# Sample attention of a hybrid decoder step: value products on four column groups, and page numbers loaded ahead of the waits

## The chip, the cores and the metric

The kernel runs on one core of a Trainium2 chip. The core has five engines with a queue of instructions each: TensorE (PE; its weight loads are shown apart as PEld), VectorE (DVE), ScalarE (ACT), GpSimd (POOL) and SyncE (SP), and 16 DMA engines that move data between HBM and on-chip memory. Engines wait for each other through semaphores that are written out by hand. The metric is the device time of one execution, in microseconds (us); times are compared as medians of several executions.

## The reference

One inference step of a two-layer decoder for a prompt of 256 tokens and for 8 samples of 8 tokens each, with shared weights. Layer 0 mixes tokens with a state-space model (S5), layer 1 with sparse attention; each is followed by a gated feed-forward network. Before the attention, the cached rows of each sample (1024 tokens, in pages of 128 that a page table points to) are also compressed into blocks. For a sample, attention has three branches whose gated sum goes on:

```python
o_cmp, p_cmp = compressed_attention(q_plain, ctx['kc'], ctx['vc'], pos)
idx = select_blocks(p_cmp, pos, ctx['ks'].shape[2])
o_sel = selected_attention_blocked(q_rot, ctx['ks'], ctx['vs'], idx, pos, qblk)
o_win = window_attention(q_rot, ctx['wk'], ctx['wv'], pos, ctx['wpos'])
o = (gates[:, :, 0] * o_cmp.reshape(hs) + gates[:, :, 1] * o_sel.reshape(hs)
     + gates[:, :, 2] * o_win.reshape(hs))
```

There are 16 query heads and 4 key/value heads of 64 features, so each key/value head serves 4 query heads; with 8 tokens a sample has 4 x 4 x 8 = 128 query rows, 32 for each key/value head.

## The kernel before

The work runs in stages: modulation vectors and S5 state tables; sixteen "units" of the S5 scan, beside which the cached pages are compressed; a gated output product and the first feed-forward network; projections of keys, values and queries; prompt attention (8 jobs); sample attention (8 jobs, one for each sample); the output projection and the second feed-forward network.

**Weights and pages come through a ring of three 2 MB slots.** SP walks a fixed list of chunks (`stream`); a chunk may be loaded when the chunk three places before it has been used, which `chunk(name)` expresses as a wait on that chunk's semaphore ahead of its DMAs. For the samples the order is k0, k1, v0, k2, v1, k3, v2, k4 and so on. A K chunk (keys) or V chunk (values) holds 8 pages of 128 KB and 512 KB of the window cache. Even pages are issued by SP (`chunk`, L400), odd ones by POOL (`odd_pages`, L1331). A page's number is first read from the table into a register by `value_load` (L398 on SP), and this stands in `chunk` behind the wait and in front of that page's DMA. K of sample b+3 waits until the value products of sample b are done (`pv_mm`), V of sample b+2 until the scores of sample b+2 are done (`s_mm`).

**The compression units.** In unit u (L435 on), SP waits until the hidden product of unit u-2 is done (`hid_mm`), then reads a page number and issues that page's DMA eight times (L447) into one of two buffers, and then issues the weight chunks (`mod...`) for the next unit. Before unit 9 it loads the second set of compression weights (L441, 1 MB), as soon as the product of unit 7 has left them. On PE each unit is `inputs_of` (L667), `modulation` (L536), `hidden_part` (L685), a small product (L698 or L701) and on even units `outputs_of` (L715). DVE does rotation and scan (L1506, L1786, L1764, and L1759 which reads the product of L715).

**A sample job** j on PE, in the order in which it is written: scores of the next sample (L862: 12 products on 32 columns of the array with 512 moving columns, in four column groups, and 4 with 16 columns); transposes of this sample's probabilities in four groups of 4, 4, 4 and 2 (L914), each copied out of PSUM by ACT (L1258; the last by L1254 and L1255); between them `finished` of the sample before (L939), and the value products (L930). There are 14 chunks of probabilities (12 of 128 cached rows, one of 63 compressed rows, one of new rows). For each chunk the whole 128 x 128 block of transposed probabilities is the stationary operand and all four heads' values (256 columns) move through it, so that each query row gets the products with all four heads; only the diagonal blocks, each head's rows with its own 64 columns, are wanted. ACT copies these out (`diagonal`, L1274, four copies), and `finished` turns the result.

ACT runs one job's steps in this order: copy out transposes 1 and 2, `finished` of the sample before (L1284), exponentials of the next sample's first part (L1243), copy out transposes 3, exponentials of its second part, copy out transposes 4, diagonal. DVE adds masks, takes maxima and scales. Behind the last sample's transposes ACT makes three high parts of the output projection's weights (L1036) before its diagonal.

Of the kernel before, what the change touches and what calls it, by code (L numbers as in the profile page):

```python
# [16 lines left out]
P = 128  # L17
D, SEQ, DB, DS, PAST, PAGE = 1024, 256, 8, 8, 1024, 128
NH, KVH, GQA, HD = 16, 4, 4, 64
# [5 lines left out]
NPG = PAST // PAGE  # L25
# [26 lines left out]
def build_step(nc, dram):  # L52
# [8 lines left out]
    with ctx:  # L61
# [189 lines left out]
        VN = carve(256)  # L251
        OD = carve(P)
        XP = SC0[:, 0:1024].rearrange("p (h n) -> p h n", h=8)
# [141 lines left out]
        def _(sp):  # L395
            def page(i):

                return sp.value_load(pages[0:1, i:i + 1], min_val=0, max_val=dram["pool_v"].shape[0] - 1)  # L398

            def chunk(name):  # L400
                n = place[name]
                _, loads, _, _ = stream[n]
                if n >= RING:
                    _, _, used_by, used_at = stream[n - RING]
                    sp.wait_ge(S(used_by), used_at)
                for dst, src, pg in loads:
                    d = dst(ring[:, n % RING, :])
                    if pg is None:
                        sp.dma_start(d, src).then_inc(S(f"ring{n % RING}"), 16)
                    elif pg % 2 == 0:  # L410
                        s = dram[src][page(pg)]
                        if src == "pool_k":
                            s = s.rearrange("p (e n) -> p e n", e=2)
                        sp.dma_start(d, s).then_inc(S(f"ring{n % RING}"), 16)  # L414
# [22 lines left out]
            for u in range(units):  # L437
                e, b = u // DB, u % DB
                if u == DB + 1:
                    sp.wait_ge(S("hid_mm"), DB)  # L440
                    sp.dma_start(w1, dram["cmp_w1"][1].rearrange("p (l n) -> p l n", n=P)).then_inc(S("w1_in"), 16)  # L441
                if u == 1:
                    sp.wait_ge(S("bt_mm"), 4)
                elif u >= 2:
                    sp.wait_ge(S("hid_mm"), u - 1)
                for j in range(NPG):
                    sp.dma_start(XT[u % 2][:, 256 * j:256 * j + 256],  # L447
                                 dram["pool_cmp"][e][page(NPG * b + j)]).then_inc(S(f"xt{u % 2}_in"), 16)
                if u + 1 < units:
                    for j in mod_of_unit[u + 1]:  # L450
                        chunk(f"mod{j}")
# [36 lines left out]
        def _(pe):  # L488
# [428 lines left out]
            def values_group(j, n):  # L917
# [11 lines left out]
                for c in range(4 * n, min(4 * n + 4, len(ops))):  # L929
                    mm = pe.matmul(PS[:, 7, 0:256], ops[c][0], ops[c][1], start=(c == 0), stop=(c == len(ops) - 1))  # L930
                if n == 3:
                    mm.then_inc(S("pv_mm"), 1)

            def finished(j):

                pe.wait_ge(S("od"), KVH * (j - NPJ + 1))
                if j > NPJ:
                    pe.wait_ge(S("o_ev"), before(NOE, j))
                pe.transpose(PS[:, 4, 0:P], OD, ident).then_inc(S("fin_mm"), 1)  # L939

# [40 lines left out]
        def _(act):  # L981
# [285 lines left out]
            def diagonal(j):  # L1267
                act.wait_ge(S("pv_mm"), j + 1)
                if j == NPJ:
                    act.wait_ge(S("small_zero"), 4)  # L1270
                else:
                    act.wait_ge(S("fin_mm"), j - NPJ)
                for hd in range(KVH):
                    act.activation(OD[32 * hd:32 * hd + 32, HD * (hd % 2):HD * (hd % 2) + HD],  # L1274
                                   PS[32 * hd:32 * hd + 32, 7, HD * hd:HD * hd + HD], ACT.Copy).then_inc(S("od"), 1)

            def finished(j):
                a = jobs[j][1]
                act.wait_ge(S("fin_mm"), j - NPJ + 1)
                for hp in range(2):  # L1280
                    r = slice(64 * hp, 64 * hp + 64)
                    o = O[r, :, SEQ + DS * a:SEQ + DS * a + DS].rearrange("p (e g) q -> p e g q", e=2)
                    i = PS[r, 4, 0:P].rearrange("p (e f g q) -> p e f g q", e=2, f=2, g=GQA)[:, :, hp]
                    act.activation(o, i, ACT.Copy).then_inc(S("o_ev"), 1)  # L1284
# [44 lines left out]
        @block.gpsimd  # L1329
        def _(pool):  # L1330
            def odd_pages(name):  # L1331

                n = place[name]
                _, loads, _, _ = stream[n]
                _, _, used_by, used_at = stream[n - RING]
                pool.wait_ge(S(used_by), used_at)
                for dst, src, pg in loads:
                    if pg is not None and pg % 2 == 1:
                        s = dram[src][pool.value_load(pages[0:1, pg:pg + 1], min_val=0, max_val=dram["pool_v"].shape[0] - 1)]
                        if src == "pool_k":  # L1340
# [106 lines left out]
            pool.memset(NP, 0.0).then_inc(S("small_zero"), 1)  # L1447
            pool.memset(OD, 0.0).then_inc(S("small_zero"), 1)
            pool.wait_ge(S("qb_zero"), 2)
            pool.wait_ge(S("small_zero"), 4)  # L1450

# [37 lines left out]
        def _(dve):  # L1489
# [378 lines left out]
            def compressed_shift():  # L1868
                dve.wait_ge(S("c_mm"), 1)
                dve.wait_ge(S("small_zero"), 4)  # L1870
                cpsum = PS[:, 7, 0:DB * NC].rearrange("p (b n) -> p b n", b=DB)
# [304 lines left out]
```

## Time and profile before

| | |
|---|---|
| time, median of 3 runs | 1132.29 us (1129.13 to 1132.63) |
| profiled execution, its own time | 1136.02 us |
| its span in the trace | 1134.1 us |
| PE busy | 1039.2 us (92%) |
| DVE busy | 818.3 us (72%) |
| ACT busy | 554.9 us (49%) |
| chain that ended last | PE 66%, DVE 24%, ACT 4%, DMA 3%, SP's queue 2% |

The profile is one execution. Busy shares are averages over stages of different kinds; what bounds a stage is read from that stage. A group of matmuls has two entries for each product in fp32 (two passes). Of overlapping matmuls the distance from start to start says more than the duration.

### The profile page before, as it was taken

To read this page: it belongs to the slowest core of one execution; us is meant where nothing else is said; L and a number is where in the kernel's file an instruction comes from. 1 tells how busy PE (TensorE), PEld (TensorE's weight loads), DVE (VectorE), ACT (ScalarE), POOL (GpSimd) and SP (SyncE) were. 2 spreads that over 40 slices of the span, in tenths; PEclk is the share of its full clock that TensorE was granted. 3 is DMA by queue.
4 is the path that set the end of the run, shared out by engine and by line. 5 is a ranking of instruction groups with operands and counts; after the bars stand their busy time and mean duration, and the time that the engine had idled before them with its cause. 6 is when DMAs were issued, how large, how long until landed. Compare 5 with 4: busy or idle time off the path is not lost.

```text
span 1134.1 us, 19596 instructions
## 1 busy us (share of the span) xinstructions
PE 1039.2 (92%) x7072; PEld 744.8 (66%) x7072; DVE 818.3 (72%) x1278; ACT 554.9 (49%) x1129; POOL 276.1 (24%) x411
## 2 busy tenths in 40 slices
PE   3599979997899999999899998899989899999995
PEld 1266646664567877777667775556667677877774
DVE  6899998997678888744764559766454788788444
ACT  3222112112757766754462437854446476776541
POOL 4268676760011211100100122024400111121000
PEclk9799989998999999999999989999999999999998
DMA  8959776888524444245422520038883034443431
GB/s 352 411 191 358 241 303 231 316 305 355 199 75 162 167 171 148 103 154 187 166 75 82 204 89 20 2 116 265 266 303 110 40 149 149 157 159 124 155 128 47
DMA packets 52530, 205.04 MB, mean 181 GB/s; under 512 B 7250, under 2 KB 36050, under 8 KB 41810
## 3 DMA queue, kind: packets, MB, share of 16 engines
q1 hardware_dynamic: 49362, 195.40, 47.2%
q0 software_dynamic: 3072, 8.39, 2.4%
q8 instruction: 56, 0.92, 0.3%
q14 instruction: 40, 0.33, 0.1%
HBM read 199.39 MB, written 4.38 MB: 180 GB/s over the span
## 4 chain that ended last, share of the span: by engine, by line
PE 66%; DVE 24%; ACT 4%; DMA 3%; SPq 2%; issue 2%; DVEq 0%; ACTq 0%
PE PS L495 17%; PE PS L504 17%; PE PS L507 16%; DVE space L1506 8%; DVE wk_sb L1506 4%; PE PS L685 4%; DVE space L1786 3%; PE PS L930 3%; PE PS L547 2%; DVE rinv L1510 2%; DVE PS L1506 1%; SPq L414 1%; DVE conv_state L1506 1%; DMA space<-cmp_w 1%; DMA ring<-win_v 1%
## 5 line engine op out<-in xcount | busy, mean ns | idle before, releaser
L507 PE MATMUL PS<-space,ring 128*128 128x320 bf16 x1344 | 378.3, 299 | 0.0
L1506 DVE TENSOR_TENSOR lo<-ring,space_rounded 128x1024 bf16<-128x1024 f32 (+1 forms) x172 | 205.7, 1200 | 192.6 <-ACT space_rounded L1036 190.8
L495 PE MATMUL PS<-space_rounded 128*128 128x320 f32 x1344 | 291.1, 338 | 3.4 <-DVE space L1506 1.4
L1036 ACT ACTIVATE space_rounded<-ring 128x1024 fp32r<-128x1024 f32 (+1 forms) x172 | 176.8, 1033 | 200.9 <-PE PS L504 198.8
L495 PEld LDWEIGHTS PS<-space_rounded 128*128 128x128 f32 x1344 | 211.1, 189 | 23.3 <-DVE space L1506 6.4
L504 PE MATMUL PS<-space_rounded,lo 128*128 128x320 bf16 x704 | 207.0, 311 | 3.7 <-DVE lo L1506 3.7
L504 PE MATMUL PS<-wk_sb,lo 128*128 128x320 bf16 x640 | 176.9, 300 | 0.0
L507 PEld LDWEIGHTS PS<-space,ring 128*128 128x128 bf16 x1344 | 132.5, 99 | 38.8
L685 PE MATMUL PS<-space 128*128 128x256 f32 (+1 forms) x512 | 119.0, 391 | 5.4 <-DMA space<-cmp_w 5.4
L685 PEld LDWEIGHTS PS<-space 128*128 128x128 f32 x512 | 97.6, 193 | 35.3 <-issue 13.2
L504 PEld LDWEIGHTS PS<-space_rounded,lo 128*128 128x128 bf16 x704 | 68.0, 97 | 49.2 <-DVE lo L1506 4.1
L1609 DVE SCALAR_TENSOR_TENSOR space<-space,vec_sb 128x336 f32<-128x336 f32 x176 | 91.6, 565 | 1.9 <-ACT space L1078 0.6
L1434 POOL COPY conv_state<-space 128x4 f32<-128x4 f32 x44 | 30.0, 682 | 230.9 <-ACT space L1070 230.9
L504 PEld LDWEIGHTS PS<-wk_sb,lo 128*128 128x128 bf16 x640 | 62.5, 98 | 29.2
L1506 DVE TENSOR_TENSOR space<-space 128x256 f32<-128x256 f32 (+6 forms) x196 | 67.0, 360 | 11.9 <-ACT space L1101 6.2
L1128 ACT ACTIVATE space<-PS,cmp_bias 128x252 f32<-128x252 f32 x16 | 7.5, 471 | 113.7 <-PE PS L685 113.6
L536 PE MATMUL PS<-ring,silc 128*32 128x512 f32 x416 | 54.7, 647 | 7.4 <-DMA ring<-w_mod 6.3
L1342 POOL DMA_DIRECT2D ring<-pool_k x32 | 23.0, 720 | 143.8 <-issue 143.8
L1786 DVE TENSOR_TENSOR_SCAN space<-space 128x1280 f32<-128x1280 f32 x16 | 55.5, 3470 | 0.6
L1078 ACT ACTIVATE space<-space,vec_sb 128x336 f32<-128x336 f32 x88 | 54.0, 660 | 1.5
L1399 POOL TENSOR_TENSOR x_sb<-space 128x512 f32<-128x512 f32 x30 | 50.2, 1674 | 2.4
L930 PE MATMUL PS<-ring,space 128*128 128x256 f32 x192 | 46.1, 383 | 3.6 <-DMA ring<-win_v 2.2
(235 smaller groups left out, 1459.0 us busy)
## 6 DMA issues: line engine op xcount, KB each, us to landing
ring<-w_mod SPq DMA_DIRECT2D x22, 2048.0 KB, 10.7
ring<-w_up SPq DMA_DIRECT2D x22, 2048.0 KB, 8.1
ring<-w_down SPq DMA_DIRECT2D x16, 1408.0 KB, 6.2
space<-pool_cmp SPq DMA_DIRECT2D x128, 128.0 KB, 3.1
ring<-w_mod_kv SPq DMA_DIRECT2D x4, 2048.0 KB, 8.6
ring<-w_kv SPq DMA_DIRECT2D x3, 2048.0 KB, 8.2
ring<-w_glu SPq DMA_DIRECT2D x2, 2048.0 KB, 8.4
space<-w_mod SPq DMA_DIRECT2D x2, 2048.0 KB, 14.1
```

The costliest lines, as they stand in the source:

```text
L495: pe.matmul(out, wr[:, p % SPLIT, at:at + P], src[0][:, k, :], start=start, stop=False)
L504: mm = pe.matmul(out, lo[:, p % SPLIT, at:at + P], src[1][:, k, :], start=False, stop=False)
L507: return pe.matmul(out, ring_hi[:, n % RING, P * tile:P * tile + P], src[2][:, k, :], start=False, stop=stop)
L536: mm = pe.matmul(PS[32 * g:32 * g + 32, 5, :], silc[:, 2 * (j % 4) + k, :], w[:, k, g, :], start=(j % 4 == 0 and k == 0), stop=(j % 4 == 3 ...
L685: mm = pe.matmul(PS[:, 6, at:at + 32 * n], w1[:, l, :], pages_of[:, :, l % 8, :], start=(l == 0), stop=(l == 15), skip_group_check=True)
L930: mm = pe.matmul(PS[:, 7, 0:256], ops[c][0], ops[c][1], start=(c == 0), stop=(c == len(ops) - 1))
L1036: act.activation(wr[:, p % SPLIT, 0:P * tiles], ring[:, n % RING, c:c + P * tiles], ACT.Copy).then_inc(S("hi_ready"), 1)
L1078: act.activation(CV[:, s, a, :], e[:, a, 0:CW], ACT.Identity, bias=conv_b[:, l, m:m + 1], scale=conv_w[:, l, m, 0:1]).then_inc(S(f"conv0_{ ...
L1399: tab(pool.tensor_tensor(tabl[:, :, 0:SEQ], pt1.rearrange("p (i t) -> p i t", i=2), pt2.rearrange("p (i t) -> p i t", i=2), op))
L1506: return dve.tensor_tensor(out, a, b, op)
L1609: post(dve.scalar_tensor_tensor(out=CV[:, s, a, :], in0=XE[:, s, a, k:k + CW], scalar=conv_w[:, l, m, k:k + 1], in1=CV[:, s, a, :], op0=AL ...
L1786: post(dve.tensor_tensor_scan(zf, decay, zf, 0.0, ALU.mult, ALU.add), "scanned")
```

## The change

The value products of a sample go head by head: the stationary operand is the 32 columns of one head, the moving operand this head's 64 columns, and the four products of a chunk write to four partition groups of the same PSUM columns. The result is then already the wanted diagonal in 64 columns, so ACT copies it out in one instruction, and `finished` picks even and odd heads with two products against columns of the identity. `OD` needs no zeroes any more.

On SP and POOL the page numbers of a K chunk are read ahead of its wait and kept in registers (`held`), and the V chunk of the same sample takes them from there. In the compression units SP reads all eight numbers ahead of the wait.

```diff
+            held = {}
             def chunk(name):
                 n = place[name]
                 _, loads, _, _ = stream[n]
+                for _, src, pg in loads:
+                    if pg is not None and src == "pool_k" and pg % 2 == 0:
+                        held[pg] = page(pg)
                 if n >= RING:
...
-                        s = dram[src][page(pg)]
+                        s = dram[src][held[pg] if src == "pool_k" else held.pop(pg)]
...
+                numbers = [page(NPG * b + j) for j in range(NPG)]
                 if u == 1:
                     sp.wait_ge(S("bt_mm"), 4)
                 elif u >= 2:
                     sp.wait_ge(S("hid_mm"), u - 1)
                 for j in range(NPG):
                     sp.dma_start(XT[u % 2][:, 256 * j:256 * j + 256],
-                                 dram["pool_cmp"][e][page(NPG * b + j)]).then_inc(S(f"xt{u % 2}_in"), 16)
+                                 dram["pool_cmp"][e][numbers[j]]).then_inc(S(f"xt{u % 2}_in"), 16)
...
-                    mm = pe.matmul(PS[:, 7, 0:256], ops[c][0], ops[c][1], start=(c == 0), stop=(c == len(ops) - 1))
+                    for hd in range(KVH):
+                        r = slice(32 * hd, 32 * hd + 32)
+                        mm = pe.matmul(PS[r, 7, 0:HD], ops[c][0][:, r], ops[c][1][:, HD * hd:HD * hd + HD],
+                                       start=(c == 0), stop=(c == len(ops) - 1))
...
-                pe.wait_ge(S("od"), KVH * (j - NPJ + 1))
+                pe.wait_ge(S("od"), j - NPJ + 1)
...
-                pe.transpose(PS[:, 4, 0:P], OD, ident).then_inc(S("fin_mm"), 1)
+                for hp in range(2):
+                    heads = ident.rearrange("p (e f n) -> p e f n", e=2, f=2)[:, :, hp, :]
+                    mm = pe.matmul(PS[64 * hp:64 * hp + 64, 4, 0:64], OD, heads, start=True, stop=True)
+                mm.then_inc(S("fin_mm"), 1)
...
-                for hd in range(KVH):
-                    act.activation(OD[32 * hd:32 * hd + 32, HD * (hd % 2):HD * (hd % 2) + HD],
-                                   PS[32 * hd:32 * hd + 32, 7, HD * hd:HD * hd + HD], ACT.Copy).then_inc(S("od"), 1)
+                act.activation(OD, PS[:, 7, 0:HD], ACT.Copy).then_inc(S("od"), 1)
```

POOL's `odd_pages` changes as `chunk` does. The rest of the diff is the smaller `OD`, the view that `finished` reads on ACT, and the counts of the zeroing semaphore.

On SP, in compression unit 8, the program before waits with its first load of a page number (TENSOR_LOAD) and reads a number ahead of each page's DMA; ISA rows are register instructions, `w_mod_kv` are the weight chunks, `cmp_w` the second compression weights:

```order
L409 DMA ring<-w_mod_kv 128x4096 [waits mod_mm]
L398 TENSOR_LOAD pages [waits hid_mm]
L398 ISA x2
L447 ISA
L447 DMA space<-pool_cmp 128x256
L398 TENSOR_LOAD pages
...
L409 DMA ring<-w_mod_kv 128x4096 [waits mod_mm] x2
L441 DMA space<-cmp_w 128x2048 [waits hid_mm]
```

The same place in the changed program:

```order
L414 DMA ring<-w_mod_kv 128x4096 [waits mod_mm]
L398 TENSOR_LOAD pages
L398 ISA x2
...
L453 ISA [waits hid_mm]
L453 DMA space<-pool_cmp 128x256
...
L414 DMA ring<-w_mod_kv 128x4096 [waits mod_mm] x2
L446 DMA space<-cmp_w 128x2048 [waits hid_mm]
```

All eight loads now stand in front of the wait for `hid_mm`, and behind it only the DMAs and a register instruction each; the two weight chunks and `cmp_w` follow as before. K chunks changed in the same way on SP and POOL, with four loads each, and V chunks have no load left.

On PE, in the job of the second sample, the program before has between two scores (from `finished`, L939, to the next sample's L862):

```order
L939 MATMUL PS<-consts_sb,space 128x128 [waits od]
L930 MATMUL PS<-ring,space 128x256 [waits tr_ev,odd1,ring1]
L930 MATMUL PS<-ring,space 128x256 x3
L914 MATMUL PS<-consts_sb,space 128x128 [waits tr_ev,p_ready]
L914 MATMUL PS<-consts_sb,space 128x128 x3
L930 MATMUL PS<-ring,space 128x256 [waits tr_ev]
L914 MATMUL PS<-consts_sb,space 63x128 [waits tr_ev,p_ready]
L914 MATMUL PS<-consts_sb,space 128x128
L930 MATMUL PS<-vc,space 128x256 [waits tr_ev]
L930 MATMUL PS<-space 128x256
L862 MATMUL PS<-ring,space 32x512 [waits odd2,ring2,s_evd]
```

and the changed program at the same place (`finished` is L950, transposes L920, values L938, scores L868):

```order
L950 MATMUL PS<-consts_sb,space 64x64 [waits od]
L938 MATMUL PS<-ring,space 32x64 [waits tr_ev,odd1,ring1]
L938 MATMUL PS<-ring,space 32x64 x15
L920 MATMUL PS<-consts_sb,space 128x128 [waits tr_ev,p_ready]
L920 MATMUL PS<-consts_sb,space 128x128 x3
L938 MATMUL PS<-ring,space 32x64 [waits tr_ev]
L920 MATMUL PS<-consts_sb,space 63x128 [waits tr_ev,p_ready]
L920 MATMUL PS<-consts_sb,space 128x128
L938 MATMUL PS<-vc,space 32x64 [waits tr_ev]
L938 MATMUL PS<-vc,space 32x64 x3
L938 MATMUL PS<-space 32x64 x4
L868 MATMUL PS<-ring,space 32x512 [waits odd2,ring2,s_evd]
```

The order of the groups and their waits is the same; each value product has become four with 32 output rows and 64 moving columns.

## Rows read from the trace of the kernel before

**Rows 1.** Windows: busy us by engine (count), PEclk, DMA share, GB/s.
```profile
780.00:790.00 10.00, 9.72 (x70) 6.15 (x68) 4.57 (x13) 4.45 (x13) 4.22 (x7) 1.00 0.90 288
769.50:773.00 3.50, 3.50 (x19) 2.78 (x17) 2.35 (x9) 1.84 (x7) 1.63 (x3) 1.00 0.98 344
150.00:154.00 4.00, 2.53 (x12) 0.22 (x4) 3.96 (x2) 1.16 (x2) 2.83 (x2) 0.64 0.99 424
```

**Rows 2.** Timeline of PE over one sample: start us, us, engine line, shapes.
```profile
774.24 2.78 PE L862 MATMUL PS<-ring,space 128*32 128x512 f32 x24
776.84 0.23 PE L862 MATMUL PS<-space 128*32 128x16 f32 x8
777.00 1.09 PE L914 MATMUL PS<-consts_sb,space 128*128 128x128 f32 x8
777.93 0.27 PE L939 MATMUL PS<-consts_sb,space 128*128 128x128 f32 x1
785.76 2.78 PE L862 MATMUL PS<-ring,space 128*32 128x512 f32 x24
```

**Rows 3.** Timeline of ACT in the same sample.
```profile
779.82 1.16 ACT L1243 ACTIVATE space<-space 128x1032 f32<-128x1032 f32 x1 [0.70 <-DVE space L1926]
781.09 0.60 ACT L1258 ACTIVATE space<-PS 128x512 f32<-128x512 f32 x1
781.58 0.72 ACT L1243 ACTIVATE space<-space 128x520 f32<-128x520 f32 x1
782.88 0.27 ACT L1254 ACTIVATE space<-PS 63x128 f32<-63x128 f32 x1 [0.49 <-PE PS L914]
```

**Rows 4.** SP's queue: timeline of one sample, then two pieces of the chain.
```profile
775.40 4.48 SPq L414 DMA_DIRECT2D ring<-pool_k  x4
...
781.29 0.35 SPq L414
784.99 6.21 DMA ring<-win_v
```

**Rows 5.** Timeline of PE where transposes and half-array products take turns.
```profile
747.06 0.66 PE L883 MATMUL PS<-consts_sb,space 128*128 128x128 f32 x4
747.64 0.65 PE L897 MATMUL PS<-space 128*64 128x256 f32 x4
```

**Rows 6.** Timeline and chain at the sample stage's two ends.
```profile
762.89 0.93 ACT L1274 ACTIVATE space<-PS 32x64 f32<-32x64 f32 x4 [2.55 <-PE PS L930]
833.19 0.93 ACT L1274 ACTIVATE space<-PS 32x64 f32<-32x64 f32 x4 [2.55 <-PE PS L930]
839.60 2.94 ACT L1036 ACTIVATE space_rounded<-ring 128x1024 fp32r<-128x1024 f32 x3
843.77 0.46 ACT L1284 ACTIVATE space<-PS 64x64 f32<-64x64 f32 x2 [0.42 <-PE PS L939]
```

**Rows 7.** SP's queue, the chain and PE around compression unit 8.
```profile
133.53 8.29 SPq L447 DMA_DIRECT2D space<-pool_cmp  x8
142.15 0.81 SPq L409 DMA_DIRECT2D ring<-w_mod_kv  x2
145.70 12.16 DMA space<-cmp_w
...
136.64 1.93 PE L536 MATMUL PS<-ring,silc 128*32 128x512 f32 x16
149.15 3.39 PE L536 MATMUL PS<-ring,silc 128*32 128x512 f32 x16
157.91 10.59 PE L685 MATMUL PS<-space 128*128 128x288 f32 x32 [5.38 <-DMA space<-cmp_w]
```

**Rows 8.** Timeline of DVE in units 9 and 10, with its idle time before.
```profile
171.30 0.55 DVE L1759 SCALAR_TENSOR_TENSOR space<-space,vec_sb,PS 128x320 f32<-128x320 f32 x1 [1.60 <-PE PS L715]
172.55 1.49 DVE L1506 TENSOR_TENSOR wk_sb<-PS,x_sb 128x1280 f32<-128x1280 f32 x1 [0.70 <-PE PS L667]
185.24 1.49 DVE L1506 TENSOR_TENSOR space<-PS,x_sb 128x1280 f32<-128x1280 f32 x1 [1.61 <-PE PS L667]
```

More of the change, by code:

```diff
@@ L251, in build_step @@
         VN = carve(256)
-        OD = carve(P)
+        OD = carve(HD)
         XP = SC0[:, 0:1024].rearrange("p (h n) -> p h n", h=8)
@@ L1268, in diagonal @@
                 act.wait_ge(S("pv_mm"), j + 1)
[L1269 to L1271 removed]
+                if j > NPJ:
                     act.wait_ge(S("fin_mm"), j - NPJ)
[L1273 to L1275 removed]
+                act.activation(OD, PS[:, 7, 0:HD], ACT.Copy).then_inc(S("od"), 1)
             def finished(j):
@@ L1282, in finished @@
                     o = O[r, :, SEQ + DS * a:SEQ + DS * a + DS].rearrange("p (e g) q -> p e g q", e=2)
-                    i = PS[r, 4, 0:P].rearrange("p (e f g q) -> p e f g q", e=2, f=2, g=GQA)[:, :, hp]
+                    i = PS[r, 4, 0:64].rearrange("p (e g q) -> p e g q", e=2, g=GQA)
                     act.activation(o, i, ACT.Copy).then_inc(S("o_ev"), 1)
@@ L1330, in _ @@
         def _(pool):
+            held = {}
             def odd_pages(name):
@@ L1335, in odd_pages @@
                 _, _, used_by, used_at = stream[n - RING]
+                for _, src, pg in loads:
+                    if pg is not None and src == "pool_k" and pg % 2 == 1:
+                        held[pg] = pool.value_load(pages[0:1, pg:pg + 1], min_val=0, max_val=dram["pool_v"].shape[0] - 1)
                 pool.wait_ge(S(used_by), used_at)
@@ L1338, in odd_pages @@
                     if pg is not None and pg % 2 == 1:
-                        s = dram[src][pool.value_load(pages[0:1, pg:pg + 1], min_val=0, max_val=dram["pool_v"].shape[0] - 1)]
+                        s = dram[src][held[pg] if src == "pool_k" else held.pop(pg)]
                         if src == "pool_k":
@@ L1447, in _ @@
             pool.memset(NP, 0.0).then_inc(S("small_zero"), 1)
-            pool.memset(OD, 0.0).then_inc(S("small_zero"), 1)
             pool.wait_ge(S("qb_zero"), 2)
-            pool.wait_ge(S("small_zero"), 4)
+            pool.wait_ge(S("small_zero"), 3)
             def spread(dst_of, src, done):
@@ L1869, in compressed_shift @@
                 dve.wait_ge(S("c_mm"), 1)
-                dve.wait_ge(S("small_zero"), 4)
+                dve.wait_ge(S("small_zero"), 3)
                 cpsum = PS[:, 7, 0:DB * NC].rearrange("p (b n) -> p b n", b=DB)
```

## The prediction

> **What bounds the kernel now.** I read the page first: PE holds most of the chain that ended last, but this is an average over stages, so I went to the two stages that the edits touch, first with the table of windows, then with the timeline of one period, then with the chain.
>
> *Samples.* In the windows PE is busy 9.72 of 10 us while the DMA engines are busy for 0.90 of the time [rows 1]: two things are nearly full at once. The timeline of one sample shows PE without a hole: scores start at 774.24 and again at 785.76, a period of 11.52 [rows 2]. Scores take 2.76 of it (to 777.00), a transpose (777.93 - 777.00) / 8 = 0.116, so 14 of them 1.6, `finished` 0.27; what is left, 6.9, is the value products, 0.49 for each of 14 chunks. From the first sample's end to the seventh's there are (833.19 - 762.89) / 6 = 11.72 a period [rows 6].
>
> SP is as full. Its first V page is issued at 781.29 in 0.35, its window at 784.99 [rows 4]: 3.70 for four issues and three loads of a page number, so a load costs (3.70 - 1.40) / 3 = 0.77. From the load ahead of the K page at 775.40 to the end of the window's issue it works about 10.8, eight loads (6.2) among it. The reader is to see that K's first page goes out 1.16 after the slot is free (scores start as soon as the value products end, at 774.24), and that PE waited for the V window, 6.21 after its issue, in the chain.
>
> *Units.* DVE works almost without a gap in this stage, except after unit 8. There the chain goes through one transfer, `cmp_w`, 12.16 from issue to landing, and PE's row at 157.91 shows 5.38 of waiting for it [rows 7]. It was issued at 145.70 behind two 2 MB weight chunks (142.15), and these behind eight pages that took 8.29. DVE then waits for PE 1.60, 0.70 and 1.61 [rows 8].
>
> **The change, part by part.**
>
> *Value products.* Each chunk becomes four products of 64 columns in four column groups, eight entries for two passes. The trace has no such product. From below: streaming alone. Scores move 512 columns in six rounds of four in 776.84 - 774.24 = 2.60, 0.43 a round, so 64 columns take 0.054 and two passes 0.11: 1.5 for 14 chunks. From above: no overlap at all, about today's 0.49, 6.9. The nearest row is the one at 776.84 [rows 2]: same 128x32 stationary block, four groups, eight entries with only 16 columns, 0.23, though streaming would need an eighth of it; that is a cost for each load and product. I take 0.23, so 3.2 instead of 6.9.
>
> Against this stand more changes of the array's shape. Where transposes and half-array products take turns, four transposes take 747.64 - 747.06 = 0.58 [rows 5], though at 0.116 they would need 0.46: 0.12 for a change of shape. Today a sample has four changes (around the scores and the 63-row chunk), afterwards nine: five more, 0.6. The Trainium skill, "TensorEngine Tiling (Array Packing)", Key Properties, says that a change of the tiling mode, not of the tile alone, drains the engine. By that rule the packing gives back part of its gain; the trace agrees, with the 0.12 above; without it the sum would be 0.6 a sample better. PE's own work is then 2.76 + 1.6 + 0.3 + 3.2 + 0.6 = 8.5 a sample. `finished` has two products for one transpose; the diagonal copy is one for four (0.93 before). Both lie beside other work except at the last sample.
>
> *What is late next.* PE is no longer alone. Count from the scores' end (777.00) [rows 2, 3]. ACT starts the next sample's exponentials at +2.82, since DVE must mask and take a maximum first, and the third copy of transposes stands behind them in its queue: 781.09 + 0.60 is +4.69. Today PE is still at earlier products then; afterwards it waits. Third quarter of the values: 0.12 + 4 x 0.23, to +5.7. The second exponentials (0.72 from 781.58) and the last two copies (0.27 each) end at about +5.9; the last two chunks with two changes of shape to +6.6. With scores that is a period of 9.5.
>
> *Transfers.* A sample brings 2 x (8 x 128 KB + 512 KB) = 3.15 MB. The rate with DMA engines full is 288 / 0.90 = 320 to 344 / 0.98 = 351 GB/s [rows 1]: 9.0 to 9.8 a sample. So the transfers are full just where PE's loop ends up, and I take 9.8.
>
> *Numbers held.* With the values alone SP's 10.8 would bind. Afterwards V has no loads and K's four stand ahead of the wait: 10.8 - 6.2 = 4.6 of issuing behind the wait, then 3.1 of loads, 7.7 in all, below 9.8. K's window leaves about 3 earlier after its slot is free, V's about 6 earlier; so a landing like the 6.21 is in time for a shorter period. POOL does the same for its half. SP's loads are hidden by its own wait for `pv_mm`; if the period fell under 7.7 they would show.
>
> *Sum of the samples.* Six periods: 6 x (11.72 - 9.8) = 11.5. The first sample, which has its data: values end 6.6 instead of 785.76 - 777.00 = 8.8 behind the scores, 2.1. The end, from 833.19 to 843.77 + 0.46: the last values save 3.1 and the diagonal 0.7, but ACT's three high parts (2.94 from 839.60 [rows 6]), now beside the products, come ahead of its diagonal and stick out by about 1.5: 2.3. Together 15.9.
>
> *Units.* With eight loads ahead of the wait the eight pages leave in about 8.29 - 7 x 0.77 = 2.9 and begin 0.8 earlier. The first weight chunk behind them leaves at about 136.3 instead of 142.15, the second as soon as the product at 136.64 has read its slot, 138.6 instead of 142.6. `cmp_w` still leaves at 145.70, now behind 4 MB that started 4 to 6 earlier, and lands near 151 to 154. PE is done with its modulation at 149.15 + 3.39 = 152.5, so its wait of 5.38 goes, or all but 1.5. What DVE gets back is its three waits, 1.60 + 0.70 + 1.61 = 3.9; after that it bounds this stage by itself and nothing more comes of it. In all other units the faster pages are covered by DVE's work. In units 0, 1 and 9, where the wait is already over, the loads cost as much ahead of the pages as between them.
>
> *Taken off.* PE will stand still more often. Where it did, the same 16 modulation entries took 3.39 instead of 1.93 [rows 7], with a granted clock of 0.64 in that window [rows 1], that is partly at the lower of the two levels. One or two such stretches, at the last sample above all: 1.5.
>
> 15.9 + 3.9 - 1.5 = 18.3. From the span, 1134.1 - 18.3 = 1115.8; 1.9 lies around the span, 1117.7; the profiled execution is 3.7 above the median of the runs, so 1114.
>
> **The rivals.**
>
> *Transfers lag.* K of sample b+3 cannot leave before the values of sample b end, and must land one period later; in a full queue it may take more than today. Then about half of each period's gain is lost, 10.8 a period: 6 x 1.0 less, 1120. For it: the DMA share of 0.90. Against it: 344 GB/s in one window.
>
> *The groups do not overlap.* If loads of 32 columns wait for products in flight, a chunk costs about 0.43, and with the changes of shape PE is back at some 11.9 a sample. Then only the end (0.7) and the units (3.9) stay, less what the extra shape changes cost: about 1129. The Trainium skill, "TensorE: Matmul & The Clock Gate", Part 3, says that weight loads overlap products in flight only where their row groups differ, and these column groups share all rows. By that rule 1129; the trace speaks against it, as 24 score products with as many loads take 2.60, which streaming alone fills.
>
> *The units give nothing.* If `cmp_w` lands no earlier, since the chunks only queue elsewhere: 1118.
>
> *Slower.* The half clock becomes the rule in the sample stage. Products of short bursts with waits between them are what preceded 3.39 for 1.93 [rows 7], a factor of 1.76. Scores 4.9, transposes and `finished` 3.3, values 3.8 to 6.7: 12.0 to 14.9. From 11.7 on it costs time; at 13.5 it is 7 x 1.8 = 12.6 more, with the units 1141. For it: value products would keep the array streaming only half of the time. Against it: scores and transposes, half of a period, still run dense, and the page's row of granted clocks stands at 9 tenths or near it in the prompt jobs too, where PE changes shape and waits in every job [rows 5].
>
> **How the numbers follow.** Forecast as worked out, with a period of 9.2 to 10.3 and the units at 2 to 3.9: 0.62, 1110 to 1118. Transfers lag 0.17, units give nothing 0.09, no overlap 0.07, slower 0.05. The range takes in a period of 9.0 with no clock lost (1107.5) and the lagging transfers with half of the units (1122); the last two cases stay out. A difference of 0.3%, 3.4 us, is about what a measurement here can tell from none. Faster by more: the first three and about half of the fourth, 0.91; within: 0.04; slower: 0.05.
>
> **What would show it.** The value products as 14 chunks of about 0.23 with transposes at 0.58 for four between them; PE waiting for ACT's third copy ahead of the third quarter; DMA share near 0.95 in the sample windows; SP's loads ahead of its waits, with K's first page 0.2 behind the end of the values; `cmp_w` landing before 154 and no waits of 1.6 on DVE in units 9 and 10. Wrong it would be with chunks at 0.4, with waits for K or V windows in every sample, or with a granted clock well under 1.00 between 755 and 830.

## The result, and the profile of the changed kernel

The changed kernel took 1124.88 us (median of four, 1121.77 to 1129.04) where the kernel before took 1132.46: a ratio of 0.9929, interval 0.9906 to 0.9952. Run once more without an edit it took 1123.45, ratio 0.9920 (0.9892 to 0.9947). So it is faster, as forecast, but by 8 to 10 us and not by 18.3, and outside the range given. The first profile is of the longest of the four runs: 1129.04, span 1127.2. Samples are counted from 0 here, so sample 7 is the last.

Three views answer to those of before. First the windows of the sample stage (columns as in [rows 1]):

```profile
750.00:760.00 10.00, 8.36 (x197) 5.07 (x196) 7.21 (x20) 5.42 (x13) 4.99 (x8) 1.00 0.78 238
760.00:770.00 10.00, 5.02 (x68) 1.93 (x72) 2.47 (x9) 2.08 (x8) 2.84 (x4) 0.69 1.03 329
780.00:790.00 10.00, 6.39 (x138) 3.96 (x132) 6.04 (x15) 4.29 (x11) 3.33 (x6) 0.84 0.92 293
```

PE was busy 9.72 of 10 us [rows 1] and is now busy 5.0 to 8.4; the granted clock, 1.00 before, falls to 0.69, that is partly to the lower level. And PE's count in a window has gone from 70 to 197. Then PE's timeline where [rows 2] was taken, with rows left out at the dots:

```profile
753.43 2.76 PE L868 MATMUL PS<-ring,space 128*32 128x512 f32 x24
...
758.18 0.66 PE L920 MATMUL PS<-consts_sb,space 128*128 128x128 f32 x4
758.77 0.65 PE L938 MATMUL PS<-ring,space 128*32 128x64 f32 x32
759.35 0.43 PE L920 MATMUL PS<-consts_sb,space 128*63 128x128 f32 x2
...
766.20 4.95 PE L868 MATMUL PS<-ring,space 128*32 128x512 f32 x24 [3.70 <-issue]
...
777.27 4.46 PE L868 MATMUL PS<-ring,space 128*32 128x512 f32 x24
...
786.44 0.54 PE L938 MATMUL PS<-ring,space 128*32 128x64 f32 x22 [1.11 <-ACT space L1270]
789.40 0.63 PE L938 MATMUL PS<-ring,space 128*32 128x64 f32 x10 [2.42 <-issue]
...
790.54 4.73 PE L868 MATMUL PS<-ring,space 128*32 128x512 f32 x24
...
801.46 4.40 PE L868 MATMUL PS<-ring,space 128*32 128x512 f32 x24
...
824.68 0.42 PE L938 MATMUL PS<-vc,space 63*32 63x64 f32 x3 [3.89 <-issue]
...
834.27 0.32 PE L938 MATMUL PS<-vc,space 63*32 63x64 f32 x8 [3.36 <-issue]
```

The value products are cheaper than forecast: a quarter of four chunks takes 759.35 - 758.77 = 0.58, the change of shape included. But the period has not moved: sample 2's scores start at 753.43, sample 7's at 811.99, 11.71 each, against 11.74 before. Four waits of 13.4 us together have come, put down to "issue", which means that PE waited for nothing that the profile shows, and four scores of 4.4 to 5.0 us in place of 2.78. Two of the waits stand inside a run of products (10 of 32 and 3 of 8 entries still to come), where the program has no wait at all.

The page's lines for the queues name something else that moved; first before, then after:

```profile
q8 instruction: 56, 0.92, 0.3%
```
```profile
q8 instruction: 61, 1.00, 0.4%
```

These are packets of 16 KB of instructions. In the stage (740 to 835) there are 5 before and 10 after. The transfers in the quarter microsecond from 822.25, inside the third wait, have one among them:

```profile
q1 hardware_dynamic: 7, 0.11, 106.9%
q8 instruction: 1, 0.02, 24.0%
```

24% of 16 engines over 0.25 us is 0.96 us: the packet starts at 822.31 and lands at 823.27, and PE goes on at 824.68, 1.4 later. In the second and the fourth wait a packet lands at 787.91 and 832.82, and PE goes on 1.5 us later each time. The first wait, of 3.70 ahead of scores, has no 16 KB packet that lands so shortly before its end (the last, at 763.55, lands 2.7 before).

In the units, PE's wait for `cmp_w` [rows 7] is down to 0.37, as forecast, and DVE's three waits [rows 8] are gone:

```profile
153.24 8.03 PE L691 MATMUL PS<-space 128*128 128x288 f32 x32 [0.37 <-DMA space<-cmp_w]
```
```profile
170.50 1.49 DVE L1518 TENSOR_TENSOR wk_sb<-PS,x_sb 128x1280 f32<-128x1280 f32 x1
```

Yet the products of the first root start at 309.20 where they started at 311.15: 1.95, not 3.9.

### The profile page after: what moved, and what is told of

It is laid out like the page before. It is cut to its first block, busy times and chain, and to the rows that moved or that the text cites. A ratio compares the mean times of both kernels' runs of the same rounds, so it can differ in the third digit from the quotient of the medians.

```text
span 1127.2 us, 20704 instructions
## 1 busy us (share of the span) xinstructions
PE 1013.8 (90%) x7768; PEld 721.0 (64%) x7768; DVE 821.4 (73%) x1278; ACT 551.0 (49%) x1105; POOL 278.9 (25%) x410
## 3 DMA queue, kind: packets, MB, share of 16 engines
q0 software_dynamic: 3072, 8.39, 2.5%
## 4 chain that ended last, share of the span: by engine, by line
PE 61%; DVE 31%; ACT 5%; issue 2%; DMA 0%; SPq 0%; DVEq 0%; ACTq 0%
PE PS L501 17%; PE PS L510 17%; PE PS L513 16%; DVE space L1518 10%; DVE space L1798 5%; DVE wk_sb L1518 5%; PE PS L868 3%; DVE PS L1518 2%; PE PS L553 2%; DVE rinv L1522 2%; DVE conv_state L1518 1%; ACT space L1255 1%; DVE space L1608 1%; DVE space L1932 1%; ACT space L1270 1%
## 5 line engine op out<-in xcount | busy, mean ns | idle before, releaser
L1270 ACT ACTIVATE space<-PS 128x512 f32<-128x512 f32 (+1 forms) x56 | 31.5, 590 | 45.5 <-PE PS L920 33.1
L1412 POOL TENSOR_TENSOR x_sb<-space 128x512 f32<-128x512 f32 x30 | 52.6, 1753 | 2.4
```

Source lines behind the costliest of these rows:

```text
L1270: act.activation(PT[0:rows, 512 * n:512 * n + 512], PS[0:rows, bk, :], ACT.Copy).then_inc(S("tr_ev"), 1)
L1412: tab(pool.tensor_tensor(tabl[:, :, 0:SEQ], pt1.rearrange("p (i t) -> p i t", i=2), pt2.rearrange("p (i t) -> p i t", i=2), op))
```

## The experiments

Two theories. *Instruction theory*: PE's entries for a sample rose from 75 to 162 (scores 32, transposes 14; values 28 to 112, `finished` 1 to 4), so the next instructions must be fetched for it (a refill) twice as often, and the refills are late. *Ring theory*: loads leave too late through three slots, so the waits are late data. A third, *clock theory*: PE's lower clock is itself the loss. Its direct test, other work on PE where it waits, was not measured. One row for each of the first nine profiles; the numbers of the others stand in their paragraphs (period: from sample 2's scores to sample 7's, a fifth; slow scores: over 4 us; a star: ahead of scores; all us):

| kernel | median | ratio to before | root's products | period | "issue" waits in the stage | slow scores |
|---|---|---|---|---|---|---|
| before | 1132.46 | | 311.15 | 11.74 | none | 0 |
| before, again | 1134.07, one run | | 309.94 | 11.52 | none | 0 |
| changed | 1124.88 | 0.9929 | 309.20 | 11.71 | 3.70* 2.42 3.89 3.36 | 4 |
| changed, again | 1123.45 | 0.9920 | 309.93 | 11.01 | 2.90* 2.15 0.96* 1.71 1.97 | 2 |
| values alone | 1129.05 | 0.9970 | 309.47 | 11.28 | 2.59* 0.62 2.82 | 3 |
| numbers alone | 1133.14 | 0.9995 | 309.35 | 11.46 | none | 0 |
| four slots | 1117.85 | 0.9877 | 309.47 | 10.43 | 2.44 | 3 |
| two groups | 1119.44 | 0.9875 | 309.35 | 10.05 | 1.75* 1.26* 0.79* | 0 |
| two groups, four slots | 1113.90 | 0.9829 | 307.47 | 9.25 | none | 0 |

**The two parts apart.** Values alone: the page numbers are loaded where they were before (`numbers[j]` and `held[...]` back to `page(...)` and `value_load` beside each issue).

> The changed kernel with every page number loaded where the kernel before loaded it; only the value products on four column groups stay. Ring theory (in the changed kernel a sample's time is the round trip of a load through the three slots: released, numbers, issue, landing): without the held numbers each round trip gets longer, the wait for cmp_w in unit 8 is back at about 5 us, and the time is 2 to 4 us over the changed kernel, 1127 to 1129. The prediction's sum: 3.9 us over it from the units alone, 1129. Rival (numbers give nothing): as the changed kernel, within 1 us.

Measured 1129.05, ratio 0.9970 (0.9948 to 0.9992). Numbers alone: the kernel before with the changed lines of `chunk`, `odd_pages` and the units.

> The kernel before with the page numbers as in the changed kernel; the value products stay as before. Ring theory: TensorE is the bound of a sample here (busy 9.7 of 10 us), so earlier loads buy nothing there, and only the units' 1 to 2 us show: 1130 to 1131.5 where the kernel before takes 1132.5. The prediction's sum: units 3.9, so 1128.6. Rival (numbers carry the whole gain of 7.6): 1125.

Measured 1133.14, ratio 0.9995 (0.9975 to 1.0016): nothing beyond the interval. But on top of the values the same numbers are worth 4 to 6 us (1129.05 to 1124.88 or 1123.45; the intervals just touch). So they pay where PE no longer fills a sample.

**A fourth slot.** The 3072 columns of split weights are idle in this stage and are as wide as a chunk. The edit, cut to its core; the rest gives the fourth slot its semaphores and makes each chunk wait for the last user of its slot:

```diff
+first_sample = place["k0"]
+turns = [place["k0"] % RING, RING, (place["k0"] + 1) % RING, (place["k0"] + 2) % RING]
+slot_of = [turns[(n - first_sample) % 4] if first_sample <= n < first_sample + 2 * DB else n % RING for n in range(len(stream))]
...
+def slot(n):
+    return ring[:, slot_of[n], :] if slot_of[n] < RING else space[:, AR + N_H:]
```

> The changed kernel with a fourth slot for the samples' keys and values (3072 columns that hold split weights before and after the sample stage), so that keys of sample b+3 leave after the scores of sample b+1 and values of b+2 after the values of b: 7 us earlier for the keys. Ring theory: TensorE's waits of 2.4 to 3.9 us in the stage go, the period falls from 12.0 to between 9.8 (the transfers at 320 GB/s) and 10.5, six periods give 9 to 13 us: 1112 to 1116. Bandwidth theory (the engines that move the data already move what they can, 260 GB/s with these small packets): period stays over 11.5, within 3 us: 1122 to 1125. Clock theory: fewer waits, so also faster, but scores still at 4.3 or more wherever a wait is left: 1117 to 1121.

Measured 1117.85, ratio 0.9877 (0.9847 to 0.9908): 6 us under the changed kernel. PE's timeline:

```profile
754.36 2.76 PE L885 MATMUL PS<-ring,space 128*32 128x512 f32 x24
...
763.24 2.81 PE L885 MATMUL PS<-space 128*32 128x512 f32 x32
...
772.12 3.41 PE L885 MATMUL PS<-ring,space 128*32 128x512 f32 x22
...
775.36 0.60 PE L885 MATMUL PS<-ring,space 128*32 128x512 f32 x2
...
783.63 0.63 PE L955 MATMUL PS<-ring,space 128*32 128x64 f32 x10 [2.44 <-issue]
...
784.77 4.93 PE L885 MATMUL PS<-space 128*32 128x512 f32 x32
...
795.79 4.46 PE L885 MATMUL PS<-ring,space 128*32 128x512 f32 x24
...
806.49 4.32 PE L885 MATMUL PS<-space 128*32 128x512 f32 x32
```

The first two periods are 8.88. Then the wait in sample 3's values comes at the same entry as in the changed kernel (10 of 32 left), and three slow scores behind it: of the 7.7 us that the five periods lie above 8.88 each, the wait makes 2.4 and the two slow scores that lie in them 3.8 (the third begins where they end). Another 1.1 is in the score at 772.12: at a granted clock of 1.00 it stands still after 11 of its 32 entries, and goes on 1.5 us after a packet of instructions has landed. So the ring was part of the loss; the wait in sample 3's values is not its.

**Where the waits stand.** The changed kernel once more, unedited.

> The changed kernel once more, unedited, for its time and a second profile. Instruction theory (TensorE's waits of 2.4 to 3.9 us that the profile puts down to no semaphore are refills of its instruction stream: in three of four an instruction packet of 16 KB starts in or just before the wait and ends 1.3 to 1.5 us before it does): the waits stand at the same instructions as in the first profile (10 records before the end of the third quarter of sample 3's values, and the compressed values of the last two samples), whatever their length; 1122 to 1129. Ring theory (those waits are late data): the waits stand where a load is waited for, ahead of scores or first values.

```profile
769.17 4.20 PE L868 MATMUL PS<-ring,space 128*32 128x512 f32 x24 [2.90 <-issue]
...
789.64 0.63 PE L938 MATMUL PS<-ring,space 128*32 128x64 f32 x10 [2.15 <-issue]
...
822.80 0.30 PE L938 MATMUL PS<-vc,space 63*32 63x64 f32 x3 [1.71 <-issue]
...
830.79 0.32 PE L938 MATMUL PS<-vc,space 63*32 63x64 f32 x8 [1.97 <-issue]
```

The same three entries (x10, x3, x8) with other lengths: these waits belong to places in the program. Those ahead of scores could be either, as PE waits for keys there too, but the traces tell them apart. Counted over PE's whole queue (products, weight loads and the queue's own waits), x10 to x3 is 1024 instructions and x3 to x8 256. The fifteen profiles of all runs have 33 waits of over 0.15 us in this stage that are put down to "issue". 19 of them stand a multiple of 256 instructions from x10, and at each PE goes on 1.3 to 1.6 us after a 16 KB packet has landed: they are refills. The other 14, the 3.70 of the first profile among them, stand at no such place, and all of them ahead of scores: they are the program's own waits there. All eight profiles with four column groups have late refills in this stage, the seven others none.

**Fewer instructions.** Two column groups of 64, two heads each, in place of four (the copy on ACT becomes 128 columns wide, and `finished` takes each head's 64 of them).

```diff
-for hd in range(KVH):
-    r = slice(32 * hd, 32 * hd + 32)
-    pe.matmul(PS[r, 7, 0:HD], ops[c][0][:, r], ops[c][1][:, HD * hd:HD * hd + HD], ...)
+for e in range(2):
+    r = slice(64 * e, 64 * e + 64)
+    pe.matmul(PS[r, 7, 0:P], ops[c][0][:, r], ops[c][1][:, P * e:P * e + P], ...)
```

> The changed kernel with the value products on two column groups of 64 (two heads each, moving 128 columns) in place of four of 32: half as many value instructions, 106 matmul records a sample for 162. Instruction theory: refills come once in 1.2 samples instead of 1.3 times a sample, the waits without a semaphore (12 us in the first profile) mostly go, though a quarter of the values takes about 1 us for 0.58: 1117 to 1121. Ring theory: TensorE's own work does not bind, so the period stays at 11 to 12: 1124 to 1128. If two groups do not overlap, a quarter takes 1.2 us or more and little is left: 1126 to 1130.

Measured 1119.44, ratio 0.9875 (0.9848 to 0.9902), with products that cost more (a quarter 1.02 for 0.58). No wait without a semaphore is left inside values; the three that are left stand ahead of scores. Then with the fourth slot:

> Two column groups together with the fourth slot. Instruction theory: no wait without a semaphore, TensorE at the higher clock throughout, period 9.5 to 10.3 (transfers, or TensorE's work of some 9.5): 1114 to 1117, a little under the four slots with four groups (1117.85). Ring theory: the four slots had taken the waits away already, so the longer values only add up to 6 x 1: 1118 to 1123.

```profile
776.79 2.78 PE L885 MATMUL PS<-ring,space 128*32 128x512 f32 x24
...
783.62 0.43 PE L937 MATMUL PS<-consts_sb,space 128*63 128x128 f32 x2
784.28 1.09 PE L955 MATMUL PS<-ring,space 128*64 128x128 f32 x16 [0.23 <-ACT space L1287]
785.31 0.43 PE L955 MATMUL PS<-vc,space 63*64 63x128 f32 x4
...
786.04 2.83 PE L885 MATMUL PS<-space 128*32 128x512 f32 x32
```

Measured 1113.90, ratio 0.9829 (0.9799 to 0.9858), the best of all: each of the five periods is 9.25, with no wait but 0.23 for ACT and every score at 2.8. The waits ahead of scores were the ring's: 10.05 - 9.25 = 0.8 a period.

**More instructions.** 32 very small products on constants ahead of each sample's first values, from the second sample on (226 entries a sample).

```diff
+if j > NPJ:
+    for _ in range(32):
+        pe.matmul(PS[0:32, 7, 0:16], C["ones"][:, 0:32], C["rot"][:, 0:16], start=True, stop=True)
```

> The changed kernel with 32 very small matmuls on constants (32 x 16 results, about 0.03 us each, 1 us to 2 us in all) ahead of the first values of each sample from the second on: 64 more matmul records a sample (226 for 162), little work, no data. Instruction theory: more refills, so more or longer waits without a semaphore, slower than the changed kernel by 3 to 8 us: 1128 to 1133. Ring theory: TensorE has 4 us a sample to spare, within 2 us: 1123 to 1127. Clock theory (idle TensorE falls to the lower clock and that is the loss): faster, since TensorE idles less: 1119 to 1123.

Measured 1128.15, ratio 0.9968 (0.9944 to 0.9992), 4.7 over the changed kernel run again, with intervals that just touch: instruction theory's side. But its profile, of an execution near its fastest (its runs went from 1123.63 to 1136.01), has six waits of 6.3 us in all, and of these only three are refills by the count above (1.52, 0.30 and 1.50): 3.3 us, not more than the changed kernel's 9.7 and 5.8. Where its longer executions lose is not shown. A second form put these 32 products in once only, ahead of sample 1's scores:

> The changed kernel with 32 very small matmuls on constants (64 records, about 2 us) once, ahead of the first scores inside the sample stage; every sample's own instructions are as they were. Instruction theory: the waits without a semaphore move 64 records forward in the program: the one 10 records before the end of the third quarter of sample 3's values to about 4 records before the end of its first quarter, the one in the compressed values of sample 6 into its second quarter, that in the compressed values of the last sample into its second quarter. Ring theory: they stay where they were. 1122 to 1129 by either.

```profile
769.90 0.44 PE L938 MATMUL PS<-vc,space 63*32 63x64 f32 x7 [0.89 <-issue]
...
771.62 4.82 PE L868 MATMUL PS<-ring,space 128*32 128x512 f32 x24 [0.91 <-issue]
...
805.14 2.78 PE L868 MATMUL PS<-ring,space 128*32 128x512 f32 x24 [1.31 <-issue]
```

One run, 1124.29. The three known places are free of waits. Of the new waits, 0.89 and 1.31 stand on the blocks of 256 instructions again, which the 64 entries and their 64 loads have moved by half a block; 0.91 does not. They came at other blocks than the three that I had counted out. So the places of the refills move with the count, but which of them will be late is not shown: with values alone, and in the last kernel below, x10 has no wait although PE's instructions are the changed kernel's.

**Less data.** 256 of 1024 columns of each window are loaded, and the rest is left out: 2.36 MB a sample.

```diff
-loads.append((lambda s: s[:, 2048:3072], dram["win_k"][b], None))
+loads.append((lambda s: s[:, 2048:2304], dram["win_k"][b][:, 0:256], None))
```

> The changed kernel with 256 of 1024 columns of each window loaded (the rest of the window's keys and values is left out), 2.36 MB a sample for 3.15, the instructions on TensorE as in the changed kernel. If refills are late because they queue behind data: the waits without a semaphore shrink below 1.5 us each or go, and with them the scores at the lower clock: 1113 to 1117. If a refill takes its 2 us or more whatever the traffic: waits at the same instructions, 1.7 us or longer, only the waits ahead of scores go: 1117 to 1121. Ring theory alone: every wait goes, period 9: 1108 to 1113.

```profile
783.04 0.64 PE L938 MATMUL PS<-ring,space 128*32 128x64 f32 x10 [1.89 <-issue]
...
784.19 5.05 PE L868 MATMUL PS<-ring,space 128*32 128x512 f32 x24
...
817.59 0.30 PE L938 MATMUL PS<-vc,space 63*32 63x64 f32 x3 [1.15 <-issue]
...
825.62 0.32 PE L938 MATMUL PS<-vc,space 63*32 63x64 f32 x8 [1.86 <-issue]
```

Measured 1119.83, ratio 0.9897 (0.9866 to 0.9929). The waits ahead of scores go (0.17 is left); x10, x3 and x8 wait as before, 1.89, 1.15 and 1.86. A quarter less data does not do away with a late refill. Whether it shortens one is not shown: the changed kernel's own two profiles have 2.42, 3.89 and 3.36 and 2.15, 1.71 and 1.97 there. The packets take 0.96 to 0.97 us here and 0.90 to 0.99 in the changed kernel, so what is late is their start: in the third wait of the first profile PE stops at 820.79 and the packet starts at 822.31.

**The numbers, where nothing else waits.** Two groups and four slots, page numbers as before.

> The four slots with two column groups (1113.9), but every page number loaded where the kernel before loaded it. If the numbers are worth what the prediction gave them (3.9 us in the units): 1118. If they are worth what they are in the kernel with the old value products (0.2 us): 1114 to 1115. Ring theory for the sample stage: with four slots there is slack, so nothing there either.

Measured 1118.84, ratio 0.9878 (0.9853 to 0.9903), 4.9 over the kernel with them. From sample 1's scores to sample 7's it takes 59.33 against 55.39, 3.9 where ring theory had nothing, and the difference stands in four waits, two for V's window and two ahead of scores (neither at a place of a refill by the count above, so late keys):

```profile
793.10 1.09 PE L949 MATMUL PS<-ring,space 128*64 128x128 f32 x16 [1.04 <-DMA ring<-win_v]
...
799.64 2.78 PE L879 MATMUL PS<-ring,space 128*32 128x512 f32 x24 [1.71 <-issue]
...
804.35 1.09 PE L949 MATMUL PS<-ring,space 128*64 128x128 f32 x16 [0.59 <-DMA ring<-win_v]
...
810.38 2.83 PE L879 MATMUL PS<-space 128*32 128x512 f32 x32 [1.21 <-issue]
```

**The kernel before, again.**

> The kernel before once more, unedited, for a second profile. By the prediction's sum TensorE's wait for cmp_w in unit 8 (5.4 us) and VectorE's three waits (3.9 us together) are there again, and the input of the first root is at about 311 us. Rival: VectorE's three waits belong to that one execution, and the units of the kernel before end within 0.5 us of the changed kernel's (309.2 to 309.9); then the page numbers had nothing to give there. 1129 to 1135.

One run, 1134.07. PE waits 6.65 for `cmp_w`, more than the 5.38 of [rows 7], but DVE only 0.4, 0.7 and 0.8 where it waited 3.9 [rows 8], and the root's products start at 309.94. The start is where the rival put it, but DVE's waits are there, at half. In the profile of the kernel above, without the numbers too, they are 3.9 again (1.58, 0.70 and 1.58), with the root's products at 310.89.

**One hole.** Why are scores slow behind a wait? Into the best kernel, one copy of 2240 columns on ACT ahead of the third copy of sample 3:

```diff
+if j == NPJ + 3:
+    act.activation(lo_sb.bitcast(BF16)[:, 0:2240], consts[:, 0:2240], ACT.Copy)
```

> Four slots with two column groups (1113.9, no refill wait, all scores at 2.8 us) and one copy of 2240 columns more on ScalarE (about 2.4 us), once, ahead of the third copy of transposes of sample 3, so that TensorE stands still for about 2.2 us where the changed kernel waits for a refill of its instructions. If a hole of 2 us brings the lower clock on the scores after it, as in the rows behind the refill waits (5.0, 4.5 and 4.4 us for 2.8): next scores at 4 to 5 us, the two after them over 4, in all 5 to 7 us slower, 1118 to 1121. If those slow scores came from the refills or the transfers themselves: scores stay at 2.8 and only the hole counts, 1115.5 to 1116.5.

Measured 1117.50, ratio 0.9841 (0.9813 to 0.9869). PE waits 2.18, and the scores stay at full clock:

```profile
788.17 1.09 PE L955 MATMUL PS<-ring,space 128*64 128x128 f32 x16 [2.18 <-ACT space L1287]
...
789.93 2.83 PE L885 MATMUL PS<-space 128*32 128x512 f32 x32
```

So a hole of 2 us is not enough by itself. The same with four groups and four slots, 1200 columns, in sample 1:

> The four slots with four column groups (1117.85, one refill wait of 2.4 us in sample 3's values, then scores of 4.9, 4.5 and 4.3 us) and one copy of 1200 columns more on ScalarE (about 1.3 us), once, ahead of the third copy of transposes of sample 1, so that TensorE's usual wait of 1.1 us there becomes about 2.3. If the thin work of this loop (TensorE busy about 8.3 of 10 us) and a hole of 2 us together bring the lower clock: the scores after it (sample 3's) take 4 to 5 us, and so do the next ones; 5 to 7 us slower unless later holes had cost the same anyway: 1118 to 1123. If only a refill does it: sample 3's scores stay at 2.8 and the three slow ones come where they came without the copy, 1118 to 1120.

Measured 1118.62, ratio 0.9857 (0.9815 to 0.9899):

```profile
768.45 0.65 PE L955 MATMUL PS<-ring,space 128*32 128x64 f32 x32 [2.20 <-ACT space L1287]
769.47 0.32 PE L955 MATMUL PS<-vc,space 63*32 63x64 f32 x8 [0.37 <-ACT space L1284]
769.72 0.32 PE L955 MATMUL PS<-space 128*32 128x64 f32 x8
769.86 4.50 PE L885 MATMUL PS<-space 128*32 128x512 f32 x32
...
780.43 2.76 PE L885 MATMUL PS<-ring,space 128*32 128x512 f32 x24
```

The same hole, no refill in it, and the scores behind it take 4.50: a hole of another origin does it too, in this loop, where PE had stood still 1.0 and 0.4 in the sample ahead (0.23 in the loop with two groups). The refill is only one way to such a hole. One slow score followed here and three behind the refill at 783.63, the last two of them with no wait over 1.12 ahead: why is open. Sample 3's x10 had no wait this time, while x3 and x8 in the last two samples had (1.76, 2.17).

## Why the prediction was wrong, point by point

**The step that failed** is "PE is no longer alone". It lists what is late next, ACT's third copy and the transfers, and takes the larger, 9.8. The products' own count is not on the list, though [rows 1] has it (70 entries in 10 us) and the change's description gives the rest: eight entries a chunk for two. With 162 entries a sample, refills become late: 9.7 us in the first profile's three waits inside values, 5.8 in the second's; the waits ahead of scores, 3.7 and 3.9, come on top. The Trainium skill, "Runtime: NRT & Kernel Launch", Instruction fetch mechanics, says that an engine's instructions come in blocks of 16 KiB, 256 at a time, and that crossing into the next costs little and is mostly hidden. The trace agrees on the block: 16 KB packets, and 125 entries (with as many weight loads and 6 waits of the queue, 256) lie between the waits at x3 and x8. It does not agree on the cost here: 0.6 to 3.9 us a wait inside values. In the kernel before, five refills fall in the stage and none is waited for. Why some of the changed kernel's packets start too late is not shown.

**Value products**: right, and too dear. 0.23 a chunk and 0.6 for changes of shape were taken; a quarter takes 0.58 with its change, so 0.12 a chunk by the 0.12 of [rows 5]. PE's own work in a sample is 8.88 less 1.11 and 0.38 of waiting for ACT, 7.4 against 8.5. The rival without overlap is out. It had a rule behind it (the Trainium skill, "TensorE: Matmul & The Clock Gate", Part 3: weight loads pass products in flight only where row groups differ); the trace disagrees, as 0.12 is near the bound of streaming alone, 0.11.

**ACT's chain**: right in place. PE waits for the third copy (1.1) and the fourth (0.4); the period is 8.88 where nothing else is late, for 9.5 (6.6 + 2.76 is 9.4).

**Transfers**: 9.8 was no floor. In the best kernel five periods of 9.25 pass without a wait for data. And the timeline of the kernel before was not quite "without a hole": the first values wait 0.26 for V's window in the period read, and 1.53 in the next. That three slots cost more than the rate does was the rival *transfers lag*: 1.0 a period there, 0.8 measured (10.05 to 9.25).

**The clock** was sized at 1.5. The four slow scores alone are 4.95 + 4.46 + 4.73 + 4.40 - 4 x 2.78 = 7.4, the second profile's two 4.0. The rival *slower* had the factor (1.76; 4.95 / 2.78 = 1.78), but made it the rule; the first slow score comes behind a hole, and what keeps later ones slow is open.

**Units**: 3.9 is not what every execution has. DVE's three waits are 3.9, 1.8, 0.4 and 3.9 in the four profiles without the numbers and nothing in the eleven with them. The root's products start at 309.47 to 311.15 in the four profiles without the numbers (mean 310.4) and at 307.47 to 309.93 in the eleven with them (309.1): 1.2, with ranges that overlap. The step "what DVE gets back is its three waits" took them as fixed by PE's wait; with values alone PE waited 6.1 for `cmp_w` and DVE 0.4.

**Numbers held**: that with the values alone SP's 10.8 would bind is not shown, as the periods are 11.28 without the numbers and 11.71 and 11.01 with them. By the medians they are worth 4 to 6 us on top of the values and nothing with the old ones. In the best kernel's two profiles 3.9 of it lies in the samples, and the root's products start 3.4 later too; one execution of each cannot divide the 4.9 of the medians.

**Ahead of the samples** the first profile gained 4.4 us that are not the change's: 71.9 from the last products ahead of the attention (664.45) to the first sample's scores (736.38), and 67.5 after. The 4.4 is more than half of the 6.9 between the two spans. In the kernel before two of the prompt's four scores of this shape ran at the lower clock (674.25 and 709.91, its own rows below); after the change all four take 2.00.

```profile
674.25 3.78 PE L846 MATMUL PS<-space 64*128 64x256 f32 x16 [0.78 <-DVE space L1506]
...
690.42 2.00 PE L846 MATMUL PS<-space 64*128 64x256 f32 x16
...
709.91 3.34 PE L846 MATMUL PS<-space 64*128 64x256 f32 x16
```

Over all profiles this stretch takes 67.5 to 73.2, with the code the same.

With fewer instructions and a fourth slot the gain is 1133.71 - 1113.90 = 19.8, near the forecast's 18.3. That does not confirm the sum: it is another kernel, its period is 9.25 for 9.8 and its other parts are not the forecast's either, so that the totals lie close is luck.

## What to carry to other kernels

Count instructions, not only columns: where an edit cuts work into many short products, set entries for each microsecond against the densest stretch that the trace has shown to run without waits. A wait inside a run of instructions that have no wait in the program is the mark of a late refill; counting the engine's instructions from one such wait to the next (here multiples of 256) shows whether a wait elsewhere is one too. Read a stage's gain from two profiles of the same kernel: here some 3 us in each of two stages came and went between two of the changed kernel.

## What the runs showed of the hardware that was not expected

- A refill of PE's instructions shows as one 16 KB packet of a queue of its own (q8), 0.9 to 1.1 us long where PE waited for it; PE went on 1.3 to 1.6 us after it had landed.
- At 162 entries in about 9 us some refills came late, at 106 in 9.25 none did. The late ones stand multiples of 256 instructions apart, and not every one is late in every run.
- Four products of 64 columns on four column groups cost 0.12 us a chunk, two of 128 on two groups (1.02 - 0.12) / 4 = 0.23, one of 256 on the whole array 0.49 in the mean [rows 2].
- A hole of 2.2 us was followed by scores at the lower clock (4.50) in the loop with four groups, and not (2.83) in the loop with two.
